# Stick-breaking attention in pairs of heads, with the cached keys after the third pair

## The diff under test

Units are grouped, and the two heads of a pair (sitting on partitions 0-63 and 64-127 of `qT` and `kT`) issue their score matmuls alternately into four banks, one head in banks 2 and 3, the other in 0 and 1. Heads 4 and 5 now come ahead of the three sample units. Gates, sums, value products and convolution outputs take banks 6 and 7 in turn. The lists of what stands between the groups are new. On VectorE `mean_gone`, which reads `mu`, stands behind all the weights of group 1; on ScalarE `ln_root`, which reads `var`, behind all of group 2. The load queue's program is the same.

```diff
-UNITS = [0, 1, 2, 3, "new", "late", "early", 4, 5, 6, 7]
+GROUPS = [(0, 1), (2, 3), (4, 5), ("new",), ("late",), ("early",), (6, 7)]
+UNITS = [x for group in GROUPS for x in group]
 NU = len(UNITS)
 NEW, LATE, EARLY = UNITS.index("new"), UNITS.index("late"), UNITS.index("early")
+NG = len(GROUPS)
+GROUP_AT = [sum(len(x) for x in GROUPS[:g]) for g in range(NG + 1)]
 PR = P // PAIRS
 R_OWN, R_SH, R_PH = 0, 2 * OWN_S, 2 * (OWN_S + HALO)
 R_END = R_PH + 2 * HALO
 HALF = PAST // 2
-STEPS = NU + 2
-FILL = {0: ([1], []), 1: ([2, 3], []), 2: ([4, 5], []), 3: ([6, 7], []), 4: ([8, 9], []), 5: ([10], []), 6: ([11], []),
-        7: ([12], []), 8: ([13], []), 9: ([14], []), 10: ([15], [0, 1]), 11: ([], [2, 3, 4, 5]), 12: ([], [6, 7])}
-OUT_STEP = {3: ["av0"], 5: ["av1"], 8: ["avs"], 9: ["os"], 10: ["av2"], 12: ["av3"]}
-O_ORDER = ["av0", "av1", "os", "av2", "av3"]
+STEPS = NG + 2
+FILL = [[["gate1", "gate2", "gate3"]],
+        [["gate4"], ["mu", "gate5"], ["gate6"]],
+        [["av0", "gate7"], ["gate8"], ["var", "gate9"]],
+        [["av1", "gate10"], ["gate11"], ["gate12"]],
+        [["av2"], ["gate13"]],
+        [["gate14"], ["gate15"]],
+        [["c0", "c1"], ["c2", "avs"]],
+        [["c3"], ["os", "c4"], ["c5", "c6"]],
+        [["c7", "av3"]]]
+O_ORDER = ["av0", "av1", "av2", "os", "av3"]
...
+def steps():
+    for g in range(STEPS):
+        for u in units_of(g):
+            yield g, "z", u
+        for name in FILL[g][0]:
+            yield g, name, None
+        for i, u in enumerate(units_of(g - 1)):
+            yield g, "t", u
+            for name in FILL[g][1 + i]:
+                yield g, name, None
...
-    for u in range(STEPS):
-        if u < NU:
-            out[f"z{u}"] = [2, 3]
-        for g in FILL[u][0]:
-            out[f"gate{g}"] = [g % 2]
-        for n in FILL[u][1]:
-            out[f"c{n}"] = [n % 2]
-        for name in OUT_STEP.get(u, ()):
-            out[name] = [7 if name in ("avs", "os") else 6]
-        if u == 1:
-            out["mu"] = [7]
-        if u == 3:
-            out["var"] = [7]
-        if 0 < u <= NU:
-            out[f"t{u - 1}"] = [4, 5]
+    turn = 0
+    for g, what, u in steps():
+        if what == "z":
+            out[f"z{u}"] = [[2, 3], [0, 1]][u % 2]
+        elif what == "t":
+            out[f"t{u}"] = [4, 5]
+        else:
+            out[what] = [6 + turn % 2]
+            turn += 1
...
-                z = psum[:, 2:4, :].rearrange("p b n -> p (b n)")[:, 0:n]
+                b = JOBS[f"z{u}"][0]
+                z = psum[:, b:b + 2, :].rearrange("p b n -> p (b n)")[:, 0:n]
...
             gate(0)
-            for u in range(STEPS):
-                if u < NU:
-                    sigmoids(u)
-                for g in FILL[u][0]:
-                    gate(g)
-                for name in OUT_STEP.get(u, ()):
-                    if name in O_ORDER:
-                        output(name)
-                if u == 2:
-                    ln_square()
-                if u == 3:
+            for g in range(STEPS):
+                new, old = units_of(g), units_of(g - 1)
+                if new:
+                    sigmoids(new[0])
+                if g == 0:
+                    sigmoids(new[1])
+                for i, names in enumerate(FILL[g]):
+                    if i:
+                        weights_T(old[i - 1])
+                    if i == 1 and len(new) == 2:
+                        sigmoids(new[1])
+                    for name in names:
+                        if name[:4] == "gate":
+                            gate(int(name[4:]))
+                        elif name in O_ORDER:
+                            output(name)
+                    if g == 2 and i == 0:
+                        ln_square()
+                if g == 2:
                     ln_root()
-                if u == 4:
+                if g == 3:
                     ln_sigmoid()
-                if 0 < u <= NU:
-                    weights_T(u - 1)
...
-            for u in range(STEPS):
-                if u < NU:
-                    weights(u)
-                for n in FILL[u][1]:
-                    conv_gated(n)
-                if "avs" in OUT_STEP.get(u, ()):
+            for g in range(STEPS):
+                for i in range(3):
+                    for name in FILL[g][i] if i < len(FILL[g]) else ():
+                        if name[0] == "c":
+                            conv_gated(int(name[1:]))
+                    if i < len(units_of(g)):
+                        weights(units_of(g)[i])
+                if "avs" in FILL[g][-1]:
                     masked_out()
-                if u == 1:
+                if g == 1:
                     mean_gone()
-                if u == 3:
+                if g == 2:
                     ln_scale()
-                if u == 4:
+                if g == 3:
                     ln_swish()
...
+            def pair_scores(u):
+                pair = UNITS[u] // 2
+                if u == 0:
+                    pe.wait_ge(const_done, 4)
+                pe.wait_ge(qk_done, PAIRS + 3 * (pair + 1))
+                both = []
+                for half in range(2):
+                    bank_free(pe, f"z{u + half}")
+                    b0 = JOBS[f"z{u + half}"][0]
+                    both.append(psum[:, b0:b0 + 2, :].rearrange("p b n -> p (b n)"))
+                for c in range(0, SEQ, 512):
+                    for half, z in enumerate(both):
+                        r = slice(DH * half, DH * half + DH)
+                        pe.matmul(z[:, c:c + 512], qT[r, pair, HALO:S0], kT[r, pair, c:c + 512], start=True, stop=True)
+                for half, z in enumerate(both):
+                    mm = pe.matmul(z[:, SEQ - P:SEQ], identb[:, :], causalb[:, :], start=False, stop=True, skip_group_check=True)
+                    done(mm, f"z{u + half}")
```

More of the change, by code:

```diff
@@ L87, with units_of @@
 HALF = PAST // 2
-STEPS = NU + 2
-FILL = {0: ([1], []), 1: ([2, 3], []), 2: ([4, 5], []), 3: ([6, 7], []), 4: ([8, 9], []), 5: ([10], []), 6: ([11], []),
-        7: ([12], []), 8: ([13], []), 9: ([14], []), 10: ([15], [0, 1]), 11: ([], [2, 3, 4, 5]), 12: ([], [6, 7])}
-OUT_STEP = {3: ["av0"], 5: ["av1"], 8: ["avs"], 9: ["os"], 10: ["av2"], 12: ["av3"]}
-O_ORDER = ["av0", "av1", "os", "av2", "av3"]
+STEPS = NG + 2
[9 more added lines that the diff above has]
+O_ORDER = ["av0", "av1", "av2", "os", "av3"]
+def units_of(g):
+    return range(GROUP_AT[g], GROUP_AT[g + 1]) if 0 <= g < NG else range(0)
+def steps():
[8 more added lines that the diff above has]
+                yield g, name, None
 def pos(head):
@@ L1202, in scores @@
                 bank_free(pe, f"z{u}")
[L1203 to L1215, removed]
+                b0 = JOBS[f"z{u}"][0]
+                z = psum[:, b0:b0 + 2, :].rearrange("p b n -> p (b n)")
                 pe.wait_ge(qblk_done, 6)
@@ L1299, in mean_squares @@
                 return pe.matmul(out_of(name)[:, 0:n], ones[:, 0, :], sq1[:, i, 0:n], start=(i == 0), stop=(i == KT - 1))
[L1301 to L1315, removed]
+            for g, what, u in steps():
+                if what == "z":
+                    if NEW <= u <= EARLY:
+                        scores(u)
+                    elif u == GROUP_AT[g]:
+                        pair_scores(u)
+                elif what == "t":
+                    transposes(u)
+                elif what[:4] == "gate":
+                    gate(int(what[4:]))
+                elif what == "avs":
+                    sample_values()
+                elif what == "os":
+                    select()
+                elif what[:2] == "av":
+                    values(int(what[2:]))
+                elif what[0] == "c":
+                    conv_out(int(what[1:]))
+                elif what == "mu":
                     pe.wait_ge(tap_done, CT * CW)
                     means("mu", 1, c_sb)
-                if u == 3:
+                else:
                     pe.wait_ge(lsq_done, 1)
                     means("var", 1, lsig)
-                if 0 < u <= NU:
-                    transposes(u - 1)
             for n in range(KT):
```

## What the kernel has to compute

```python
q, k = rmsnorm(q), rmsnorm(k)                       # per head, 64 wide
z = einsum('bqhd,bkhd->bhqk', q, k) * 64 ** -0.5
log_one_minus = where(mask, log_sigmoid(-z), 0.0)   # mask: k_pos < q_pos
between = cumsum(log_one_minus, axis=3, reverse=True) - log_one_minus
a = where(mask, exp(log_sigmoid(z) + between), 0.0) @ v
c = silu(layernorm(causal_dwconv(glu))) @ w_conv_out + b_conv_out
x = x + (sigmoid(g_attn) * (a @ w_attn_out) + sigmoid(g_conv) * c) @ w_out
# prompt: 1024 keys; sample: 2048 cached keys and values, then the new ones
```

## Where the time went without the edit

| | |
|---|---|
| time, median of 3 runs | 429.0 us (428.8 to 429.7) |
| profiled execution, slowest core (core 5) | 429.0 us span |
| spans of the 8 cores | 423.1 to 429.0 us |
| TensorE (PE) busy | 380.9 us, 89% |
| VectorE (DVE) busy | 284.0 us, 66% |
| ScalarE (ACT) busy | 213.1 us, 50% |
| attention stage on core 5, first scores to first `a` product | 165.5 to 260.4 us |

### Its profile

One profiled execution on the slowest core, in us unless ns is written; L12 is line 12 of the kernel. 1 busy time (PEld: TensorE's weight loads), 2 busy tenths in 40 slices (PEclk: granted clock), 3 DMA queues, 4 the chain that ended last, 5 costly groups with the idle time before them and its releaser, 6 DMA issues.

```text
span 429.0 us, 7718 instructions; the slowest of 8 cores (423.1 to 429.0 us)
## 1 busy us (share of the span) xinstructions
PE 380.9 (89%) x2891; PEld 340.4 (79%) x2891; DVE 284.0 (66%) x502; ACT 213.1 (50%) x407; POOL 165.9 (39%) x224
## 2 busy tenths in 40 slices
PE   1779999999879999997899999999988988859983
PEld 1557787999879997787368799998888888749873
DVE  3899972017946766553066353248999999997775
ACT  3534441026515556457153621457666766664552
POOL 2923221121523221000000000134888788787994
PEclk9999999999969998999699999999999999988998
DMA  7955430567600003999943155877778888857811
GB/s 207 314 189 175 120 125 0 154 192 215 226 0 2 1 2 77 286 334 331 325 166 101 50 159 178 281 259 236 230 248 268 266 268 259 258 203 276 256 54 53
DMA packets 24420, 78.72 MB, mean 183 GB/s; under 512 B 4024, under 2 KB 5048, under 8 KB 23872
## 3 DMA queue, kind: packets, MB, share of 16 engines
q1 hardware_dynamic: 24240, 78.10, 58.4%
q10 hardware_dynamic: 144, 0.14, 0.1%
HBM read 76.61 MB, written 1.62 MB: 182 GB/s over the span
## 4 chain that ended last, share of the span: by engine, by line
PE 49%; DVE 31%; DMA 6%; issue 5%; ACT 4%; POOL 3%; DVEq 1%; SPq 0%; ACTq 0%; POOLq 0%
PE bank L1149 16%; PE bank L1165 11%; DVE cvt L1079 11%; DVE flo L362 7%; PE bank L1130 5%; DMA ck<-in_ck 4%; PE bank L1212 3%; DVE ssum L875 3%; ACT fhi L798 2%; PE bank L1230 2%; PE bank L1331 2%; PE bank L1243 2%; POOL ksq_parts L545 2%; DVE hlo L888 2%; DVE hc L882 2%
## 5 line engine op out<-in xcount | busy, mean ns | idle before, releaser
L1149 PE MATMUL bank<-h,ring 128*128 128x140 f32 (+1 forms) x576 | 80.0, 299 | 0.0
L1149 PEld LDWEIGHTS bank<-h,ring 128*128 128x128 f32 x576 | 78.1, 194 | 1.0 <-issue 0.8
L362 POOL TENSOR_TENSOR flo<-ring,fhi 128x384 bf16<-128x384 f32 x44 | 56.7, 1298 | 5.9 <-ACT fhi L798 5.9
L1079 DVE SCALAR_TENSOR_TENSOR cvt<-upb,prm,cvt 128x138 f32<-128x138 f32 x88 | 54.6, 670 | 0.0
L362 DVE TENSOR_TENSOR flo<-ring,fhi 128x640 bf16<-128x640 f32 x44 | 45.6, 1050 | 8.7 <-ACT fhi L798 8.0
L1149 PE MATMUL bank<-xg,ring 128*128 128x140 f32 x352 | 46.5, 285 | 0.0
L582 POOL CAST xb<-xg 128x140 bf16<-128x140 f32 x8 | 3.1, 386 | 111.3 <-ACT xg L802 111.3
L798 ACT ACTIVATE fhi<-ring 128x1024 fp32r<-128x1024 f32 x44 | 44.7, 1043 | 1.1 <-DMA ring<-in_wstream 1.1
L1149 PEld LDWEIGHTS bank<-xg,ring 128*128 128x128 f32 x352 | 43.4, 190 | 0.0
L934 DVE SCALAR_TENSOR_TENSOR c_sb<-u_sb,prm,c_sb 128x170 f32<-128x170 f32 x120 | 38.8, 393 | 0.0
L545 POOL TENSOR_TENSOR ksq_parts<-ksq,ksq_parts 128x384 fp32r<-128x384 f32 (+1 forms) x12 | 18.4, 1534 | 46.3 <-ACT ksq L692 46.3
(11 more groups left out here) (169 smaller groups left out, 738.1 us busy)
## 6 DMA issues: line engine op xcount, KB each, us to landing
ring<-in_wstream SPq DMA_DIRECT2D x118, 512.0 KB, 5.1
xst<-in_xw SPq DMA_DIRECT2D x8, 512.0 KB, 5.6
ck<-in_ck SPq DMA_DIRECT2D x4, 1024.0 KB, 17.0
cv<-in_cv SPq DMA_DIRECT2D x4, 1024.0 KB, 16.4
prm<-in_prm SPq DMA_DIRECT2D x1, 935.5 KB, 11.0
x<-in_x SPq DMA_DIRECT2D x1, 560.0 KB, 21.1
out_y<-y_sb SPq DMA_DIRECT2D x2, 207.0 KB
out_u_tail<-u_sb SPq DMA_DIRECT2D x1, 400.0 KB, 3.4
```

The source lines that it names most:

```text
L362: return eng.tensor_tensor(flo[:, s % NPART, w], chunk(SPLIT[s], t0, P * (t1 - t0)), fhi[:, s % NPART, w].bitcast(F32), ALU.subtract)
L1079: dve.scalar_tensor_tensor(out=y, in0=upb[:, b, x, k:k + CO], scalar=par("ffw", FW * j + k), in1=y, op0=ALU.mult, op1=ALU.add).then_inc(af ...
L1149: mm = pe.matmul(out_of(name)[:, at:at + n], chunk(c, k), x[:, k, :], start=(k == 0), stop=(k == KT - 1))
```

## Forecast, written ahead of the run

TensorE was taken to bound the attention stage: 429.0 - 7.6 (cached keys) - 7.6 (pairs) + 5.8 + 3.0 (gate 6 wait and clock) + 5.7 (smaller waits) = 428.3 us, called 428.5, range 424.0 to 434.0.

## On the chip

New time over old: 1.0112, so slower.

The kernel became slower: 433.4 us median (433.2 to 435.6, 4 runs) against 429.4 us (428.8 to 430.3, 4 runs), a ratio of 1.0112 with a 95% interval of 1.0078 to 1.0145. The profiled execution has 431.7 us on its slowest core, core 5; the spans of the 8 cores are 427.1 to 431.7 us. The spans of the two profiled executions differ by 2.7 us (429.0 to 431.7), less than the 4.0 us between the medians; what is added up on core 5 goes by the spans.

The account below looks back on a forecast made before the run.

Parts of the forecast that it names:

- the pairs: Attention scores: two heads' matmuls overlap on the array's halves, so a pair costs one head's time; 7.6 us saved.
- the cached keys: Attention stage: with heads 4 and 5 ahead, TensorE's 4.6 us load wait and 3.0 us of low clock go.
- The gains: Attention stage: 7.6 us from the load wait and its low clock, and 7.6 us from overlapping heads.
- Gate 6: Gate projection sharing bank 6 with `mu`: TensorE idles about 5.8 us for `mean_gone`, then loses 3.0 us at half clock.
- the list of bank waits: TensorE waits for banks at gates 3, 5, 6, 8, 9, 11 and `av1`; no stall from the cached keys on.
- The smaller waits: Bank waits: gates 3 and 5 about 0.5 each, 8 1.6, 9 0.5, 11 0.8, `av1` 1.8; about 5.7 us.
- The named way to the other side: Attention scores: the two heads' matmuls do not overlap, 7.6 us stay, about 436 us; slower by over 0.2% had 0.37.

## Afterwards

### Why the prediction was wrong

The prediction was 428.5 us, about no change with a lean to faster, from 424.0 to 434.0; measured were 433.4 us against 429.4, slower by 1.1%.

**The main cause.** The new bank assignment and the new order on ScalarE and VectorE made TensorE wait for banks in three places, 5.5 us ahead of gate projection 6 (gate 6 below), 3.0 us ahead of the first scores (0.7 of them were there before) and 1.8 us ahead of `av1`, a product with the values. On the slowest core it ran at about half clock behind each. That cost more than the pairs and the cached keys gave. With just these three waits taken away (`mean_gone` ahead of the weights of units 2 and 3, gate projection 0 in bank 7, `ln_root` one gate earlier), the change kept in everything else, the kernel took 418.2 us: 15.2 us less than the changed one, 2.6% below the kernel before. So the three waits, with the low clock behind them, cost 15.2 us, and all the rest of the change gave about 11.

**The gains were right.** The wait of 4.6 us for the cached keys and about 3.0 us of low clock behind it went: no wait of that kind is in the trace after, and the "late" scores with their mask take 3.9 us instead of 6.9. That two heads on different rows of the array overlap was argued from narrow matmuls on its columns; a pair takes 1.99 us, one head took 1.98. That is 7.6 us at full clock for four pairs; between a kernel with alternating heads and the same one with the heads in one go, both without the three waits, the stage differed by 7.5 us on a core at full clock.

**Gate 6 was right in its mechanism.** The prediction followed gate 6 through bank 6 to `mu`, to `mean_gone` behind the weights of unit 3, to a sigmoid behind the transposes of unit 1, and gave 5.8 us and 3.0 us of clock behind it. Measured: 5.5 and 2.2 (4.10 us for 1.91). With `mu` read early alone the kernel took 425.7 us, 7.7 less.

**The step that failed: the list of bank waits, taken as complete.** It began with gate 3, behind the first scores, and put nothing ahead of them. The first pair needs banks 0 and 1 besides 2 and 3, and bank 0 still held gate projection 0, which ScalarE reads only behind a 1.28 us table load. The old kernel's first scores, in banks 2 and 3, did not touch it. So the first scores start 2.4 us after the last read of the norms' sums instead of 0.1, and run at a clock of 0.50: 2.3 us of wait and 1.3 net of clock on core 5 (3.0 lost in the pair and gates 1 to 3, less 1.7 that the kernel before lost to its own low clock there, in gate 1). Cores 2 and 4 had the wait and not the low clock. With gate projection 0 in bank 7 alone the kernel took 429.7 us, 3.7 less.

**A term that was too small: the clock behind a short wait.** The 1.8 us wait of `av1` for `var` was forecast at 1.8, without a clock loss. `av1` took 3.63 us on core 5 where 1.90 is its time: 1.7 more. It lost 1.1 to 1.7 us so on five of the eight cores, nothing on three. Moving `ln_root` one place ahead, together with the two other edits, took off 3.8 us more than the two came to by themselves.

**A term left out: work cut up by hand-overs.** A gate that starts behind a wait takes 2.17 us in the chain where it took 1.94 in a run of two. Four of them on core 5, and 6.13 for 5.73 us of the sample values, make about 1.3 us.

**Terms that were too large.** The smaller waits came to 4.0 us with that of `av1`, not 5.7, and gate 6 to 7.7 with its clock, not 8.8.

Summed on core 5: 428.3 + 2.3 + 1.3 + 1.7 + 1.3 - 1.7 - 1.1 = 432.1 us, against a span of 431.7 profiled. Runs of the program differ more than this on the slowest core, so the last 0.4 us are not explained. The terms missing or too small come to 6.6 us, those too large to 2.8: that the time still fell inside the range of 424.0 to 434.0 is in part luck, as the two kinds of error partly cancelled.

**The named way to the other side was not what happened.** It said that the heads might not overlap, with 436 us. They do; with each head's scores issued in one go the changed kernel took 446.9 us, and the one without the waits 430.2 for 418.2. The prediction's 7.6 us were the right size for the overlap alone, which is 7.5 us on a core at full clock. Issuing the heads in one go costs more than that in the measured time, 12.0 us, because four of the eight cores then also lost clock.

**What stays open.** The cached keys were not moved back alone. That the reordering without the overlap comes to nothing (430.2 against 429.8 us) is shown for the sum; that it is the 7.6 us of the cached keys against the small bank waits that stay (1.8 + 0.6 = 2.4 us), the cut-up work (1.3) and low clock at the start (up to 4.9, less the 1.7 of before) is a reckoning from rows.

### What to carry to other kernels

Before pairing or reordering work on the busiest engine, list for each bank who had it last and where in its program the reader stands, from the first job on, the ones set up ahead of the loop too. A read that is cheap (0.85 us here) blocks for as long as everything queued ahead of it on its engine: moving it ahead of two units' weights was worth 7.7 us. And price an added wait with the work behind it at the lower clock: the three here, of 5.5, 3.0 and 1.8 us, lost another 2.2, 3.0 and 1.7 us behind them on the slowest core.

### What the runs showed of the hardware

- The granted clock fell behind waits much shorter than the 5.5 us one: behind 1.8 us `av1` ran at 0.53 on core 5, and took 3.0 to 3.6 us on cores 0, 2, 4, 5 and 7 (0.93 over 200 to 225 us) but 1.97 at 1.00 on the others. A wait does not decide it alone: behind the 3.0 us ahead of the first scores, the first pair was slow on six cores and at full clock on cores 2 and 4. In the kernel without the three waits the one of 1.3 us ahead of gate 8 left it at 1.00 on all cores. The Trainium skill, page "TensorE: Matmul & The Clock Gate", section "What's actually happening", tells of a gate that passes half the pulses when the array was idle and all when it was busy, 1.2 and 2.4 GHz; the granted clocks of 0.50 (gate 6) and 1.00 (the stage without the three waits) agree with these two levels.
- Alternating heads and heads in one go differ in clock, not only in overlap. Without the three waits, behind the same 0.9 us gap, all eight cores stayed at 1.00 from 158 to 225 us with alternating heads, and four of eight fell to 0.79 or 0.86 over 158 to 182 us with heads in one go. Why those four and not the others isn't shown.
- In the changed kernel with heads in one go, core 0 stayed at 0.50 for 15.6 us behind gate 6's wait; on core 5 only gate 6 itself, 3.9 us, was slow (0.54), behind a wait of the same 5.5 us. The 15.6 us hold for core 0 alone.
